# A hybrid encoder trunk: dependencies kept per 512-column block in three mixer phases

**Profiler page.** One profiled execution on the slowest core, in us unless ns is written; L12 is line 12 of the kernel. 1 busy time (PEld: TensorE's weight loads), 2 busy tenths in 40 slices (PEclk: granted clock), 3 DMA queues, 4 the chain that ended last, 5 costly groups with the idle time before them and its releaser, 6 DMA issues.

```text
span 12024.6 us, 159792 instructions; the slowest of 8 cores (11926.0 to 12024.6 us)
## 1 busy us (share of the span) xinstructions
PE 7563.9 (63%) x57120; PEld 5096.9 (42%) x57120; DVE 3481.8 (29%) x5114; ACT 2344.7 (19%) x3640; POOL 2424.1 (20%) x3108
## 2 busy tenths in 40 slices
PE   4824576766672573788793457756675455747777
PEld 1313111755671221677531221145675322236666
DVE  3442354222222232111145225532222223311111
ACT  1022134111102021222102123311101111211221
POOL 2242211110110101333323321111111010022332
PEclk9955555555555787899896555555555567867888
DMA  4311000000000623101241200000000043230000
GB/s 167 139 56 40 22 12 15 15 11 18 16 7 17 201 101 122 51 30 34 95 154 62 68 22 12 11 19 18 15 12 15 11 159 121 73 110 29 22 29 22
DMA packets 287278, 647.49 MB, mean 54 GB/s; under 512 B 44320, under 2 KB 94112, under 8 KB 282144
## 3 DMA queue, kind: packets, MB, share of 16 engines
q1 hardware_dynamic: 214560, 415.69, 11.0%
q0 software_dynamic: 71936, 221.58, 4.9%
HBM read 415.59 MB, written 221.51 MB: 53 GB/s over the span
## 4 chain that ended last, share of the span: by engine, by line
PE 54%; DVE 12%; ACT 9%; DMA 8%; POOL 7%; issue 7%; SPq 2%; DVEq 1%; ACTq 0%; POOLq 0%
PE ps L176 54%; DVE arena L176 12%; POOL arena L176 7%; ACT arena L176 7%; DMA arena<-mlp_w 2%; ACT L176 2%; SPq L171 1%; DMA XS<-arena 1%; DMA arena<-ZT 1%; DMA outT<-arena 1%; DMA arena<-YT 1%; DVEq L90 1%; DMA arena<-w_in 0%; DMA arena<-XS 0%; DMA arena<-xa_wkv 0%
## 5 line engine op out<-in xcount | busy, mean ns | idle before, releaser
L176 PE MATMUL ps<-arena 64*64 64x64 f32 (+4 forms) x49280 | 6288.8, 314 | 2112.4 <-DVE arena L176 1556.6
L176 PEld LDWEIGHTS ps<-arena 128*128 128x128 bf16 (+3 forms) x49280 | 4411.5, 152 | 4150.2 <-issue 3216.5
L176 ACT ACTIVATE arena<-ps 128x256 bf16<-128x256 f32 (+5 forms) x2532 | 1207.6, 481 | 5985.1 <-PE ps L176 5178.4
L176 DVE TENSOR_TENSOR arena<-ps,arena 128x512 f32<-128x512 f32 (+5 forms) x1744 | 1128.6, 650 | 3997.0 <-PE ps L176 3481.8
L176 POOL TENSOR_TENSOR arena<-arena 128x256 bf16<-128x256 bf16 (+4 forms) x1296 | 1170.9, 903 | 1477.3 <-ACT arena L176 832.3
L176 ACT ACTIVATE arena<-arena 128x512 f32<-128x512 f32 (+9 forms) x810 | 812.1, 1009 | 2597.7 <-DMA arena<-XS 905.8
L176 PE MATMUL ps<-arena,sb_cst 128*128 128x512 f32 (+2 forms) x736 | 623.5, 972 | 1064.0 <-ACT arena L176 870.9
L176 DVE TENSOR_TENSOR arena<-arena 128x512 f32<-128x512 f32 (+5 forms) x1096 | 798.7, 729 | 1061.3 <-ACT arena L176 615.4
L176 PE MATMUL ps<-arena,onesb 128*128 128x512 bf16 (+2 forms) x832 | 231.9, 409 | 1056.8 <-ACT arena L176 746.4
L176 PEld LDWEIGHTS ps<-arena,sb_cst 128*128 128x128 f32 (+2 forms) x736 | 145.0, 236 | 1290.3 <-issue 1290.1
L176 POOL TENSOR_TENSOR arena<-arena,sb_cst 128x512 f32<-128x512 f32 (+2 forms) x176 | 251.9, 1431 | 1823.5 <-DVE arena L176 1790.7
(11 more groups left out here) (30 smaller groups left out, 1086.8 us busy)
## 6 DMA issues: line engine op xcount, KB each, us to landing
ZT<-arena POOLq DMA_DIRECT2D x352, 256.0 KB, 2.3
arena<-ZT SPq DMA_DIRECT2D x352, 256.0 KB, 3.8
XS<-arena POOLq DMA_DIRECT2D x256, 256.0 KB, 2.9
arena<-XS SPq DMA_DIRECT2D x256, 256.0 KB, 5.8
arena<-mlp_w SPq DMA_DIRECT2D x128, 512.0 KB, 4.3
arena<-xT SPq DMA_DIRECT2D x128, 256.0 KB, 6.6
arena<-XS SPq DMA_DIRECT2D x256, 128.0 KB, 2.2
arena<-w_in SPq DMA_DIRECT2D x16, 1460.0 KB, 7.7
```

The source lines that it names most:

```text
L176: E.rec.append(lambda e: getattr(e, opname)(**kw2).then_inc(esem, 1))
```

**Starting point.**

- time, median of 2 runs: 12100.54 us (12026.27 to 12174.81)
- profiled execution, own time: 12026.18 us
- span of the slowest core: 12024.6 us (cores 11926.0 to 12024.6)
- busy: PE, PEld, DVE, ACT, POOL: 63%, 42%, 29%, 19%, 20%
- LRU, first layer: 576 to 815 us
- retention, first layer: 815 to 1335 us
- DeltaNet, first layer: 2036 to 3940 us

**Reference program.**

```python
# D_MODEL 1024, BATCH 16, SEQ 2048, CHUNK 64, 4 heads of 64 in each mixer
def retention(q, k, v, gate, pos, gn_gain):
    q = rope(q, pos) * 64 ** -0.5;  k = rope(k, pos)
    scores = einsum(q, k) * intra_decay            # inside a chunk of 64
    cross  = einsum(q, state) * xi                 # state carried over chunks
    state  = state * chunk_decay + einsum(k * zeta, v)
    return groupnorm(intra + cross) * silu(gate)

def rg_lru_branch(xb, gb, ...):
    xc = causal_conv4(xb) + conv_b
    r = sigmoid(blockdiag(xc, wa) + ba);  i = sigmoid(blockdiag(xc, wx) + bx)
    log_a = -8 * r * softplus(-lam)
    u = sqrt(1 - exp(2 * log_a)) * (i * xc)
    h[t] = exp(log_a[t]) * h[t-1] + u[t]           # scan over 2048 steps
    return h * gelu(gb)

def gated_deltanet(qkv, gate, b_raw, a_raw, ...):
    q, k, v = split(silu(causal_conv4(qkv)))
    q = l2norm(q) * 64 ** -0.5;  k = l2norm(k);  beta = sigmoid(b_raw)
    gc = cumsum(-exp(a_log) * softplus(a_raw + dt_bias))   # inside a chunk
    # then a 64x64 triangular solve in each chunk, and a delta rule over chunks
```

**Patch.** A tile can now carry a tracker for each 512-column block instead of one for the whole, and a view names the trackers that its columns touch. The LRU, retention and DeltaNet preparation code is rewritten as loops over the four blocks: each loop body holds the whole sequence of steps for one block. The LRU scan takes the last column of the block before as its initial value. The product of IG and XC moves from VectorE to GpSimd. In DeltaNet the result of the norm goes into TT instead of X.

```diff
-class View:
-    __slots__ = ("tile", "ap")
-
-    def __init__(self, tile, ap):
-        self.tile = tile
-        self.ap = ap
-
-
-class Tile:
-
-    def __init__(self, ctx, t):
-        self.t = t
+class Trk:
+    __slots__ = ("w", "wdma", "rd")
+
+    def __init__(self):
         self.w = {}
         self.wdma = True
         self.rd = {}
-        ctx.tiles.append(self)
+
+
+class View:
+    __slots__ = ("trks", "ap")
+
+    def __init__(self, trks, ap):
+        self.trks = trks
+        self.ap = ap
+
+
+class Tile:
+
+    def __init__(self, ctx, t, nblk=1, blk=None):
+        self.t = t
+        self.trks = [Trk() for _ in range(nblk)]
+        self.blk = blk
+        ctx.trks.extend(self.trks)
 
     def __getitem__(self, idx):
-        return View(self, self.t[idx])
+        trks = self.trks
+        if self.blk is not None and isinstance(idx, tuple) and len(idx) == 2 and isinstance(idx[1], slice):
+            cs = idx[1]
+            start = cs.start or 0
+            stop = cs.stop if cs.stop is not None else self.blk * len(self.trks)
+            trks = self.trks[start // self.blk:(stop - 1) // self.blk + 1]
+        return View(trks, self.t[idx])
 
     def v(self, ap):
-        return View(self, ap)
+        return View(self.trks, ap)
...
-                (outs if k in OUT_KEYS else ins).append(v.tile)
+                (outs if k in OUT_KEYS else ins).extend(v.trks)
...
+        if nblk > 1:
+            assert len(shape) == 1 and shape[0] % nblk == 0
+            return self.c.tile(ap, nblk, shape[0] // nblk)
...
+    def conv4_blk(self, out, x, l, colbase, P, j, bias_col=None):
+        c = self.c
+        w = lambda k: self.col(l, colbase + k, P)
+        lo0, hi = j * 512, (j + 1) * 512
+        if bias_col is None:
+            c.dve.tensor_scalar(out=out[0:P, lo0:hi], in0=x[0:P, lo0:hi], scalar1=w(3), scalar2=None, op0=ALU.mult)
+        else:
+            c.dve.tensor_scalar(out=out[0:P, lo0:hi], in0=x[0:P, lo0:hi], scalar1=w(3), scalar2=self.col(l, bias_col, P),
+                                op0=ALU.mult, op1=ALU.add)
+        for sh in (1, 2, 3):
+            lo = max(sh, lo0)
+            c.dve.scalar_tensor_tensor(out=out[0:P, lo:hi], in0=x[0:P, lo - sh:hi - sh], scalar=w(3 - sh), in1=out[0:P, lo:hi],
+                                       op0=ALU.mult, op1=ALU.add)
+
     def phase_lru(self, l):
         c, ar = self.c, self.ar
         c.barrier()
@@ -531,15 +562,8 @@
         WA = ar.alloc(128, (128,), F32)
         WX = ar.alloc(128, (128,), F32)
         SP_ = ar.alloc(128, (8,), F32)
-        XB = ar.alloc(128, (S,), F32)
-        GB = ar.alloc(128, (S,), F32)
-        XC = ar.alloc(128, (S,), F32)
-        RG = ar.alloc(128, (S,), F32)
-        IG = ar.alloc(128, (S,), F32)
-        A_ = ar.alloc(128, (S,), F32)
-        U_ = ar.alloc(128, (S,), F32)
-        H_ = ar.alloc(128, (S,), F32)
-        YB = ar.alloc(128, (S,), BF16)
+        XB, GB, XC, RG, IG, A_, U_, H_ = [ar.alloc(128, (S,), F32, nblk=4) for _ in range(8)]
+        YB = ar.alloc(128, (S,), BF16, nblk=4)
         for ch in range(2):
             for W, nm in ((WA, "lru_wa"), (WX, "lru_wx")):
                 c.pool.memset(ap=W[:, :], constant=0.0)
@@ -558,31 +582,32 @@
             for b in range(BL):
                 self.load_seq_rows(XB, self.ZT, 1024 + ch * 128, 128, b)
                 self.load_seq_rows(GB, self.ZT, 1280 + ch * 128, 128, b)
-                self.conv4(XC, XB, l, C_LCW + ch * 4, 128, bias_col=C_LCB + ch)
                 for j in range(4):
                     sl = slice(j * 512, (j + 1) * 512)
+                    self.conv4_blk(XC, XB, l, C_LCW + ch * 4, 128, j, bias_col=C_LCB + ch)
                     p = self.ps()
                     c.pe.matmul(out=p[:, :], lhsT=WA[:, :], rhs=XC[:, sl], start=True, stop=True)
                     c.act.activation(out=RG[:, sl], in_=p[:, :], func=AF.Sigmoid, bias=self.col(l, C_LBA + ch))
                     p = self.ps()
                     c.pe.matmul(out=p[:, :], lhsT=WX[:, :], rhs=XC[:, sl], start=True, stop=True)
                     c.act.activation(out=IG[:, sl], in_=p[:, :], func=AF.Sigmoid, bias=self.col(l, C_LBX + ch))
-                c.act.activation(out=A_[:, :], in_=RG[:, :], func=AF.Exp, scale=SP_[:, 4:5])
-                c.act.activation(out=U_[:, :], in_=RG[:, :], func=AF.Exp, scale=SP_[:, 5:6])
-                c.dve.tensor_scalar(out=U_[:, :], in0=U_[:, :], scalar1=-1.0, scalar2=1.0, op0=ALU.mult, op1=ALU.add)
-                c.dve.tensor_scalar(out=U_[:, :], in0=U_[:, :], scalar1=0.0, scalar2=None, op0=ALU.max)
-                c.act.activation(out=U_[:, :], in_=U_[:, :], func=AF.Sqrt)
-                c.dve.tensor_tensor(out=IG[:, :], in0=IG[:, :], in1=XC[:, :], op=ALU.mult)
-                c.dve.tensor_tensor(out=U_[:, :], in0=U_[:, :], in1=IG[:, :], op=ALU.mult)
-                c.dve.tensor_tensor_scan(out=H_[:, :], data0=A_[:, :], data1=U_[:, :], initial=0.0, op0=ALU.mult, op1=ALU.add)
-                c.pool.tensor_tensor(out=RG[:, :], in0=GB[:, :], in1=GB[:, :], op=ALU.mult)
-                c.pool.tensor_scalar(out=RG[:, :], in0=RG[:, :], scalar1=0.044715, scalar2=1.0, op0=ALU.mult, op1=ALU.add)
-                c.pool.tensor_tensor(out=RG[:, :], in0=RG[:, :], in1=GB[:, :], op=ALU.mult)
-                c.act.activation(out=RG[:, :], in_=RG[:, :], func=AF.Tanh, scale=0.7978845608028654)
-                c.pool.tensor_scalar(out=RG[:, :], in0=RG[:, :], scalar1=0.5, scalar2=0.5, op0=ALU.mult, op1=ALU.add)
-                c.pool.tensor_tensor(out=RG[:, :], in0=RG[:, :], in1=GB[:, :], op=ALU.mult)
-                c.dve.tensor_tensor(out=YB[:, :], in0=H_[:, :], in1=RG[:, :], op=ALU.mult)
-                self.store_seq_rows(self.YT, 256 + ch * 128, 128, b, YB)
+                    c.act.activation(out=A_[:, sl], in_=RG[:, sl], func=AF.Exp, scale=SP_[:, 4:5])
+                    c.act.activation(out=U_[:, sl], in_=RG[:, sl], func=AF.Exp, scale=SP_[:, 5:6])
+                    c.dve.tensor_scalar(out=U_[:, sl], in0=U_[:, sl], scalar1=-1.0, scalar2=1.0, op0=ALU.mult, op1=ALU.add)
+                    c.dve.tensor_scalar(out=U_[:, sl], in0=U_[:, sl], scalar1=0.0, scalar2=None, op0=ALU.max)
+                    c.act.activation(out=U_[:, sl], in_=U_[:, sl], func=AF.Sqrt)
+                    c.pool.tensor_tensor(out=IG[:, sl], in0=IG[:, sl], in1=XC[:, sl], op=ALU.mult)
+                    c.dve.tensor_tensor(out=U_[:, sl], in0=U_[:, sl], in1=IG[:, sl], op=ALU.mult)
+                    init = 0.0 if j == 0 else H_[:, j * 512 - 1:j * 512]
+                    c.dve.tensor_tensor_scan(out=H_[:, sl], data0=A_[:, sl], data1=U_[:, sl], initial=init, op0=ALU.mult, op1=ALU.add)
+                    c.pool.tensor_tensor(out=RG[:, sl], in0=GB[:, sl], in1=GB[:, sl], op=ALU.mult)
+                    c.pool.tensor_scalar(out=RG[:, sl], in0=RG[:, sl], scalar1=0.044715, scalar2=1.0, op0=ALU.mult, op1=ALU.add)
+                    c.pool.tensor_tensor(out=RG[:, sl], in0=RG[:, sl], in1=GB[:, sl], op=ALU.mult)
+                    c.act.activation(out=RG[:, sl], in_=RG[:, sl], func=AF.Tanh, scale=0.7978845608028654)
+                    c.pool.tensor_scalar(out=RG[:, sl], in0=RG[:, sl], scalar1=0.5, scalar2=0.5, op0=ALU.mult, op1=ALU.add)
+                    c.pool.tensor_tensor(out=RG[:, sl], in0=RG[:, sl], in1=GB[:, sl], op=ALU.mult)
+                    c.dve.tensor_tensor(out=YB[:, sl], in0=H_[:, sl], in1=RG[:, sl], op=ALU.mult)
+                    c.pool.dma_start(out=self.YT.v(256 + ch * 128, 128, b * 4 + j), in_=YB[:, sl])
...
-        f32 = lambda: ar.alloc(128, (S,), F32)
-        Q, Kt, V, G, COS, SIN, T1, T2, KZ, KV, G64, SS = [f32() for _ in range(12)]
-        QH = ar.alloc(128, (S,), BF16)
-        KH = ar.alloc(128, (S,), BF16)
-        QX = ar.alloc(128, (S,), BF16)
+        f32b = lambda: ar.alloc(128, (S,), F32, nblk=4)
+        Q, Kt, V, G, COS, SIN, T1, T2, KZ = [f32b() for _ in range(9)]
+        KV, G64, SS = [ar.alloc(128, (S,), F32) for _ in range(3)]
+        QH = ar.alloc(128, (S,), BF16, nblk=4)
+        KH = ar.alloc(128, (S,), BF16, nblk=4)
+        QX = ar.alloc(128, (S,), BF16, nblk=4)
...
+        bv = lambda t_, j: View(t_.trks[j:j + 1], t_.t[:, j * 512:(j + 1) * 512].rearrange("p (n i) -> p n i", i=64))
         bc = lambda k0, n: self.CST.v(self.CST.t[:, k0:k0 + 64].unsqueeze(1).to_broadcast([128, n, 64]))
+
+        def rope_blk(dst, src, j):
+            sl = slice(j * 512, (j + 1) * 512)
+            p = self.ps()
+            c.pe.matmul(out=p[:, :], lhsT=rot, rhs=src[:, sl], start=True, stop=True)
+            c.dve.tensor_tensor(out=T2[:, sl], in0=p[:, :], in1=SIN[:, sl], op=ALU.mult)
+            c.pool.tensor_tensor(out=dst[:, sl], in0=src[:, sl], in1=COS[:, sl], op=ALU.mult)
+            c.pool.tensor_tensor(out=dst[:, sl], in0=dst[:, sl], in1=T2[:, sl], op=ALU.add)
+
         for b in range(BL):
             self.load_seq_rows(COS, self.TAB["COSA"], 0, 128, b)
```

(107 more changed lines are left out.)

**Predicted.** Bound by chains across engines, not by an engine: LRU +160, DeltaNet +200 and retention -56 sum to +304 us on 12026 to 12175, so about 12370 us, range 12200 to 12520.

**Effect.** Slower: a run takes 3.3% more time than it did.

| | before | after |
|---|---|---|
| time, median | 12075.0 us (10 runs) | 12462.25 us (11 runs) |
| profiled execution, own time | 12026.18 us | 12382.89 us |
| span of the slowest core | 12024.6 us | 12381.3 us |

The change makes the kernel slower: the ratio is 1.0326, with a 95% interval of 1.0283 to 1.0369. Some runs of either kernel have a lower granted TensorE clock on some cores, so the ratio leaves these out, and in what follows kernels are compared by the length of their stages in the traces, and whole times only by the quickest run of each on one chip.

The account below looks back on a forecast made before the run.

Parts of the forecast that it names:

- every added load of 1.28 us in the LRU and in q and k on the chain: LRU, q and k: a table load starts only after its wait has ended, so none of its 1.28 us is hidden.
- The LRU was forecast at +20 us a pass, +160: LRU: blocks follow one another, so costs paid once are paid four times; about +20 us a pass, eight passes.
- load term of 11.5 us: LRU: three table loads a pass become twelve, 9 x 1.28 = 11.5 us.
- 9 us for round trips, hops and short instructions: LRU: three more VectorE-TensorE-ScalarE trips, about 2.3 us each, 7 us; hops and short instructions perhaps 2 us.
- DeltaNet was forecast at +27 us a pass and rounded down to +200: DeltaNet preparation: q, k and gate lengthen, v and later products give back; eight passes make +216, taken as +200.
- forecast +14 each: DeltaNet q and k: loads +7.7 us, TensorE trips +7.5, short instructions about 5, less the 5.97 us wait.
- forecast +9: DeltaNet gate part: six more table loads, partly hidden, +9 us.
- the v part and the products behind it do pipeline and give back about 10 us: DeltaNet preparation: blocks overlap in the v part and the products behind it, giving back about 10 us by estimate.
- Retention was forecast at -7 us a pass, -56: Retention: KZ transposes no longer wait 34.18 us for the whole tile; three of four groups hide behind GpSimd.
- The wait for X: DeltaNet q and k: the load into X now starts early, removing a 5.97 us wait.
- The rival: Whole kernel: engines run ahead across blocks, only removed waits count (-56 and -143), about 11900 us; chance of faster 0.06.

**Why the prediction was right, and where it missed.**

The change took the LRU, retention and DeltaNet phases from whole-tile steps to loops in which one 512-column block runs through all its steps, with a tracker for each block. The kernel became 3.3% slower (ratio 1.0326, 1.0283 to 1.0369). The forecast was slower, 12370 us; the median was 12462 us, within its range of 12200 to 12520.

**The main cause is the order of emission.** Every engine works in its program order, and in the LRU and in the q and k parts of DeltaNet's preparation each block's last step stands ahead of the next block's first. So the blocks do not overlap: each runs through a ring over three or four engines, 19.0 us a block in the LRU and 11.6 us in q and k. With the same blocks, the same trackers and the same instructions, but the loop cut so that each group of steps is emitted for all four blocks before the next group, the three phases took 664 us less, 249 us less than before the change. The Trainium skill (PSUM — Partial Sum Buffer, Engine vs sequencer instructions) has the queues of ScalarE, VectorE and GpSimd as strict FIFO; the 8.3 us that ScalarE waits in each LRU block agree.

**Table loads are almost half of the loss, by an estimate.** The forecast had every added load of 1.28 us in the LRU and in q and k on the chain. In q and k that is exact: with the functions replaced so that no table changes, a block fell from 11.58 to 9.02 us, two loads. In the gate part one of the two hides. In the LRU only 1.9 of 3.85 us a block came back, because GpSimd's GELU products run beside ScalarE's chain and end shortly after it. For the added loads alone this gives an estimate of 12 x 1.28 = 15.4 us for q and k, 3 x 1.28 = 3.8 for the gate and 9 x 0.62 = 5.6 for the LRU a pass, 8 x 24.8 = 198 of the 445 us by which the two phases grew. No run splits what is left; the traces show TensorE round trips of 2.32 us each and short instructions in it.

**The LRU was forecast at +20 us a pass, +160;** a pass went from 54.3 to 76.4 us, +22.1, and the stage grew by 165, less than 8 x 22.1, because the pause between two groups of channels fell from 13.5 to 7.5 us. That the sum was right is in part luck: its load term of 11.5 us was too large (5.6 by the estimate above), and its 9 us for round trips, hops and short instructions too small (16.5 are left).

**DeltaNet was forecast at +27 us a pass and rounded down to +200;** it was +35 a pass, +280. In its second preparation q and k, each with the wait for its input ahead of it, grew by 14.5 and 15.3 us (forecast +14 each), and the gate part by 10.8 (forecast +9). The term that failed is "the v part and the products behind it do pipeline and give back about 10 us": they gave back 5.1, and the overlap hardly any of it. The wait for the v rows, 5.9 us, went away; apart from it the v part, a convolution and a Silu, became longer, 13.2 us instead of 12.0, though VectorE ran ahead in it, and the products behind it only went from 12.7 to 12.3. A copy that names the trackers of all four blocks holds ScalarE back there, but with that mended a pass was only 0.5 us shorter, as VectorE and GpSimd then slow each other. And taking 216 as 200 had no row behind it.

**Retention was forecast at -7 us a pass, -56;** it was -3.8, -30. The mechanism was right: 8 us of transposes moved beneath GpSimd's work. What was left out is that GpSimd sets the time there, and its 24 short instructions took 33.5 us where six long ones took 28.5.

**The wait for X,** the buffer into which the rows of q, k and v are loaded, 5.97 us, went as forecast. Two of its three waits a pass did not need the finer trackers: with one tracker a tile they stayed away too, since the norm's result no longer goes into X. The one for q did need them; with one tracker it was back, 5.84 us.

**The rival**, that engines run ahead across blocks (about 11900 us), fell: each convolution of a q, k or LRU block starts right behind the last product of the block before. In the v part, with no product behind its Silu, VectorE did run ahead.

The errors of the terms were +5, +80 and +26 us against the forecast sum of +304; the stages give +415. The forecast's own addition is also low: 304 on 12026 to 12175 has its middle at about 12405, not 12370. The profiled spans differ by only 357, because in the profiled execution of before the slowest core had a granted clock of 0.80 in the last stage, where after had 0.83, 62 us for the same work.

**What to carry to other kernels.**

Finer dependencies let engines overlap only if their program order lets them: emit a step for all blocks and then the next step, or delay one block against the next (which no run here tried), and look for the instruction on each engine that stands between two blocks. Before cutting a chain into n blocks in block order, count what is paid once in it, here the table loads and the round trips, and pay it n times. Price each instruction as a short one too: where VectorE ran ahead in blocks, in the v part, the blocks still took longer than the whole. A tracker's gain and an order's loss can hide each other: here the trackers gained 240 us (in the change's order) and the order cost 664 (with its trackers), and only kernels that changed one of them told them apart.

**What the runs showed of the hardware.**

- A change of ScalarE's table costs 1.28 us and no more: with both loads of a q block gone the block was 2.56 us shorter, and between the end of an activation and the start of the one behind a load lay 1.3 us (606.35 to 607.66 in an LRU block). The Trainium skill (ScalarE: Activation LUTs, What ACT_TABLE_LOAD costs) puts a drain of about 1.38 us on top of the 1283 ns; the trace has the 1283 ns and not the drain.
- VectorE and GpSimd slow each other when both run on SBUF data without a gap: products of 512 columns took 1.02 us instead of 0.65 on VectorE and 1.71 instead of 1.26 to 1.45 on GpSimd, and a copy of 8 columns 0.65 instead of 0.19. The Trainium skill (SBUF — State Buffer, Who interferes with whom) names the port pair that the two share; the longer durations agree with that.
- On GpSimd, four products of 512 columns took 4 x 1.26 = 5.0 us, one of 2048 columns 4.5, and a dependent one started 0.20 us after the one before it.
